# Hybrid decoder layer with a top-4-of-32 MoE: projection ahead of the down product, wide weight units up to pair 14, four biases in a row

## Chip, cores and metric

One core of one Trainium2 chip. The metric is the device time of one execution of the whole layer in microseconds (us), as the median of several runs. Everything is float32.

## The reference, cut to what matters

256 tokens of 1024 channels go through a mixer (attention, retention, gates), then a mixture of experts, then a gated projection of a second input `p`, then a norm. The change sits in the last two.

```python
logits = xf @ w_router + b_router                # 32 experts, top 4 a token, softmax over the 4
# for each expert e, on its tokens:
gu  = xb @ w_gate_up[e] + b_gate_up[e]           # 1024 -> 2048, even columns glu, odd lin
glu = jnp.minimum(gu[:, ::2], 7.0)
lin = jnp.clip(gu[:, 1::2], -7.0, 7.0)
act = glu * jax.nn.sigmoid(1.702 * glu) * (lin + 1.0)
y   = act @ w_down[e] + b_down[e]                # 1024 -> 1024, weighted and summed per token
# afterwards, on all tokens:
ple_gate = jax.nn.sigmoid(rms_norm(h, ple_norm) @ w_ple_gate)
h = h + ple_gate * (p @ w_ple_proj)              # p: 256 x 256, w_ple_proj: 256 x 1024
```

An expert has 12 MiB of weights, so the 32 experts have 384 MiB, and each byte is used once.

## The kernel before, in words

**Pairs.** The experts are worked through in 16 pairs (p = 0 to 15). Each expert of a pair has 64 places for its tokens, and the two stand side by side in the 128 columns of the stationary operand (`AB`), so that one expert's product fills half of TensorE's columns and the other's the other half, at the same time. Pair p on TensorE goes in this order:

1. the biases (`bias`, L1536): a product of a 32-row picker `ind` with 32 rows of `bgu`, one for each of the four gate_up banks (PSUM banks 4 to 7). The bias rows of bank 4+n lie on partitions 32n to 32n+31, so the four banks use four different row groups of the array;
2. gate_up (`gate_up_pair`, `piece`, L1596): 8 rows of products with 4 banks each, 128 instructions;
3. the scatter of the pair before into banks 0 to 3 (L1567);
4. eight transposes of the activations into banks 4 and 5 (`act_transposes`, L1645), which ScalarE copies to SBUF (L688, semaphore `at_saved`);
5. down into banks 6 and 7 (`down_wide` L1674, `down_pair` L1695, in pair 15 `down_last` L1710), two halves with the transposes of `comb` (L1555) between them;
6. the gather of the tokens of the next pair (`gather`, L1528) into banks 4 and 5, in two halves. VectorE multiplies each half by a gain and stores it as `xg` (`save_gathered`, L1169, semaphore `xg_saved`). The next gate_up reads `xg`, and its biases for banks 4 and 5 (n = 0, 1) may only be written once that bank's gather has been read.

In the kernel before the biases are spread: those of n = 2 and 3 first, then the first products into banks 6 and 7, then the bias of n = 0, its first product, the bias of n = 1, its first product. Thus the save of the second half of the gather is beside products.

**The ring of weights.** Weights come over one DMA queue (SyncE issues, L559) into a ring of 10 places of 2 MiB each (four `slot` tensors and `down_slot`, two places each). A narrow unit is 2 MiB, 16 KB per partition, and fills one place; a wide one is 4 MiB, 32 KB per partition, and fills two places that belong to one tensor. The list `STREAM` gives the order; a `None` behind a unit is the second place of a wide one. A unit is issued when the unit 10 places before it has been used (`ring_used`). `wide(p, kind)` says which are wide: gate_up of pairs 5 to 12, down of pairs 5 to 11. A wide gate_up takes its weight rows in another order, so the gather for a wide pair reads every fourth channel of `h` (`by_wide_rows`), and that for a narrow pair every second (`by_rows`). The activations of a pair with a wide down are transposed from every eighth column instead of every fourth. TensorE starts a wide gate_up in two steps of 4 rows, each of which waits for its two wide units (one per expert); a narrow one in four steps of 2 rows.

**The projection** `p @ w_ple_proj` needs neither experts nor mixer, and is done in pair 12 (`PROJ_PAIR`). Its weights and `p` (1.25 MiB together) take one ring place behind the gate_up of pair 12. `p` is transposed into bank 4 between the two halves of down (`p_transposes`, L1653), ScalarE copies that, and after down the 16 matmuls of `projection` (L1659) go into banks 4 to 7. ScalarE copies banks 4 and 5 out (`proj_act`), VectorE banks 6 and 7 (L1148, `proj_dve`). TensorE waits for `proj_act` before the gather, and for `proj_dve` before the biases of pair 13.

**The start.** Six throwaway matmuls (L1322, each two instructions) run on TensorE before the constants and the first half of `x` are there; then `x` is transposed (L1328) and the first product with weights comes (L1343).

Of the kernel before, what the change touches and what calls it, by code (L numbers as in the profile page):

```python
# [155 lines left out]

PROJ_PAIR = 12
WIDE_FROM = 5
def wide(p, kind="gu"):

    return WIDE_FROM <= p <= PROJ_PAIR if kind == "gu" else WIDE_FROM <= p < PROJ_PAIR


def rows_per(p):
# [5 lines left out]


def dn_steps(p):
    return DN_STEPS // 2 if wide(p, "dn") else DN_STEPS


STREAM = []
for _p in range(PAIRS):
    for _s in range(gu_steps(_p)):
        for _h in range(2):
            STREAM += [("gu", _p, _s, _h)] + [None] * wide(_p, "gu")  # L180
    if _p == PROJ_PAIR:
        STREAM.append(("proj", _p, 0, 0))
    for _s in range(dn_steps(_p)):
        for _h in range(2):
            STREAM += [("dn", _p, _s, _h)] + [None] * wide(_p, "dn")
OUTSIDE = ("gu", 0, 2, 1)
STREAM.remove(OUTSIDE)
PLACE = {unit: u for u, unit in enumerate(STREAM) if unit}
# [38 lines left out]
def build(nc, a, out):  # L227
    ctx = ExitStack()
    with ctx:
# [26 lines left out]

            return [s[:, 4096 * n:4096 * (n + 1)].rearrange("p (k n) -> p k n", k=KT) for n in range(2)]

        job_gu = halves(slot[2]) + halves(slot[3])
# [5 lines left out]
        def slot_of(kind, p, step=0, half=0):  # L265
            at = PLACE[kind, p, step, half] % RING
            assert (kind, p, step, half) != OUTSIDE
            return two_slots[(at - 1) % RING // 2] if kind != "proj" and wide(p, kind) else ring[at]
# [251 lines left out]
        def _(sp):  # L520
# [30 lines left out]
            def load_unit(u):  # L551

                kind, p, step, half = STREAM[u]
                e = 2 * p + half
                if wide(p, kind):
# [59 lines left out]
            for u in range(RING, N_UNITS):  # L615
                if STREAM[u] is None:
                    continue
                kind, p, step, half = STREAM[u]
                if p == PAIRS - 1 and (kind, step) in FINE:
                    if half == 0:  # L620
                        for v in (u, u + 1):
                            ring_used(sp, v - RING)
                        for s in range(len(FINE[kind, step])):
                            for v in (u, u + 1):
                                load_fine(v, s)
                    continue
# [10 lines left out]
                if kind != "proj" and wide(p, kind):  # L637
# [45 lines left out]
        def _(actE):  # L683
# [121 lines left out]
            for p in range(PAIRS):  # L805
                for n in range(GU):
                    sigmoid(p, n)
                for n in range(2):
                    save_activations(p, n)
                if p == PROJ_PAIR:  # L810
                    actE.wait_ge(p_transposed, 1)
                    copy(pT, bank[4][:, :].rearrange("p (k n) -> p k n", k=2)).then_inc(pT_saved, 1)
                    for n in range(2):
                        actE.wait_ge(proj_done, n + 1)
                        copy(proj[:, 0, 512 * n:512 * (n + 1)], bank[4 + n][:, :]).then_inc(proj_act, 1)


# [50 lines left out]
        def _(dve):  # L868
# [237 lines left out]
            def pair(p):  # L1106
# [30 lines left out]
                    pair_picker(p + 1)  # L1137
                if p == 0:
                    save_gathered(1, (0, 1))
                dve.wait_ge(ct_done, p + 1)  # L1140
                v.tensor_copy(combT, bank[5][:, 0:T]).then_inc(ct_saved, 1)  # L1141
                for n in range(DN):
                    dve.wait_ge(dn_done, DN * p + (n + 1))
                    v.tensor_copy(Y[:, CHUNK * n:CHUNK * (n + 1)], bank[6 + n][:, :]).then_inc(y_saved, 1)  # L1144
                if p == PROJ_PAIR:
                    for n in (2, 3):
                        dve.wait_ge(proj_done, n + 1)
                        v.tensor_copy(proj[:, 1, 512 * (n - 2):512 * (n - 1)], bank[4 + n][:, :]).then_inc(proj_dve, 1)  # L1148
                if 0 < p < PAIRS - 1:
                    save_gathered(p + 1, (4, 5))  # L1150

# [135 lines left out]
        def _(pe):  # L1287
# [30 lines left out]
                last.then_inc(unit_done, 1)  # L1318

            pe.wait_ge(s_zero, 1)  # L1320
            for i in range(6):
                mm(bank[7][:, 0:T], small[:, 0:P], small[:, 0:T], start=True, stop=True)  # L1322
            pe.wait_ge(s_cmain, 16)
            for t in range(TT):
# [259 lines left out]
            def gate_up_pair(p):  # L1584
# [14 lines left out]

                if p:  # L1600
                    pe.wait_ge(ind_made, p + 1)
                    pe.wait_ge(y_saved, DN * p)
                if p == PROJ_PAIR + 1:
                    pe.wait_ge(proj_dve, 2)
                if p:
                    for n in (2, 3):
                        bias(bank[4 + n], n, AB)
                pe.wait_ge(xg_saved, 2 * p + 1)
                for m in range(steps):
                    fine = ld_fine["gu", m] if p == PAIRS - 1 and ("gu", m) in FINE else None  # L1610
                    if not fine:
                        ring_landed(pe, "gu", p, m)
                    if p == 0 and m == GU_STEPS // 2:
                        pe.wait_ge(xg_saved, 2)
                    if m < steps - 1:
                        for j in range(r):
                            if fine:
                                pe.wait_ge(fine[j], 32)
                            for n in (2, 3, 0, 1):
                                if p and m == 0 and j == 0 and n < 2:  # L1620
                                    pe.wait_ge(xg_saved, 2 * p + n + 1)
                                    bias(bank[4 + n], n, AB)
                                last = piece(n, m, j)
                            if ("gu", p, m) in HALF and j == 0:
                                last.then_inc(half_used, 1)
                        last.then_inc(unit_used, 1)
                    if p == 0 and m == 1:
                        transpose_weights()
# [10 lines left out]

            def act_transposes(p, n):  # L1640

                pe.wait_ge(act_made, GU * (p + 1) if wide(p, "dn") else GU * p + 2 * (n + 1))
                for j in range(4):
                    columns = act[:, 4 * n + j::8] if wide(p, "dn") else act[:, 512 * n + j:512 * (n + 1):4]
                    last = nc.tensor.transpose(bank[4 + n][:, j * P:(j + 1) * P], columns, ident)  # L1645
                last.then_inc(at_done, 1)

            def p_transposes():

                pe.wait_ge(ld_tail["p"], 16)  # L1650
                for k in range(2):
                    for t in range(TT):
                        last = nc.tensor.transpose(bank[4][:, k * T + t * P:k * T + (t + 1) * P], prow[:, t, k * P:(k + 1) * P], ident)  # L1653
# [26 lines left out]
            def down_pair(p):  # L1680

                for q in range(DN_STEPS):
                    ring_landed(pe, "dn", p, q)
                    pe.wait_ge(at_saved, 2 * p + q + 1)
                    if q:
# [93 lines left out]
            for p in range(PAIRS):  # L1779
# [9 lines left out]
                if p < PAIRS - 1:  # L1789
                    act_transposes(p, 0)  # L1790
                    act_transposes(p, 1)
                else:
                    pe.wait_ge(jobs_made, 1)
                    n_jobs = pe.value_load(jobs_i[0:1, MAX_JOBS:MAX_JOBS + 1], min_val=0, max_val=MAX_JOBS)
                if p == PAIRS - 1:
                    down_last(p)
                elif wide(p, "dn"):
                    down_wide(p)
                else:
                    down_pair(p)  # L1800
                if p == PROJ_PAIR:
# [97 lines left out]
```

## Time and profile before

| | us |
|---|---|
| median of 3 runs | 1182.75 |
| lowest, highest | 1182.58, 1183.29 |
| the profiled execution, its own time | 1182.36 |
| its span, from the first to the last instruction | 1180.5 |
| TensorE (PE) matmul busy | 1161.8 |
| VectorE (DVE) busy | 276.6 |
| ScalarE (ACT) busy | 112.0 |

A PE that is busy 98% of the span is the first thing to see. The DMA queue of the weights is the second: the row of the 16 DMA engines' busy share shows 9 (90% and more) from the eighth slice of 29.5 us to the last but two. Pairs 2 to 4 take 54.3 us each, pairs 5 to 11 take 57.9 to 59.3, pair 12 takes 61.6, pairs 13 and 14 take 54.3 again, as measured from the last instruction of one gather to that of the next.

### The profile page before, as it was taken

What the parts mean: (1) busy time and instruction counts of PE and PEld (TensorE: products, weight loads), DVE (VectorE), ACT (ScalarE), POOL (GpSimd) and SP (SyncE); (2) the same over time, 40 slices, a digit from 0 to 9 for tenths busy, and PEclk for the clock granted to TensorE, in tenths of its full rate; (3) what the DMA queues carried; (4) which work ended last, traced back from release to release, by engine and by line L of the source; (5) the groups of instructions that cost most, each with busy time, mean ns of one, the idle gap of its engine ahead of it and who ended that gap; (6) DMA issues with size and microseconds to landing.
All of it is one profiled execution on the core that took longest, in us unless ns stands there. A gap on an engine that the chain in (4) does not pass through costs nothing.

```text
span 1180.5 us, 12289 instructions
## 1 busy us (share of the span) xinstructions
PE 1161.8 (98%) x5338; PEld 570.4 (48%) x5338; DVE 276.6 (23%) x735; ACT 112.0 (9%) x237; POOL 1.4 (0%) x8
## 2 busy tenths in 40 slices
PE   9999999999999999999999999999999999999997
PEld 8868886733343333343434444444444334434334
DVE  3124302333312121212121212121212111213124
ACT  1124410200000000000000000000000010000022
POOL 0000000000000000000000000000000000000000
PEclk9999999999999999999999999999999999999999
DMA  9833349399999999999999999999999999999980
GB/s 345 328 143 143 143 188 386 147 427 401 427 427 423 427 427 429 436 429 428 430 436 426 432 432 431 431 428 434 429 430 431 422 427 422 427 427 425 416 332 37
DMA packets 40088, 443.10 MB, mean 375 GB/s; under 512 B 5064, under 2 KB 9824, under 8 KB 19808
## 3 DMA queue, kind: packets, MB, share of 16 engines
q1 hardware_dynamic: 39696, 441.99, 89.2%
q8 instruction: 44, 0.72, 0.2%
q10 hardware_dynamic: 304, 0.28, 0.1%
q14 instruction: 12, 0.10, 0.0%
q0 software_dynamic: 32, 0.01, 0.0%
HBM read 441.22 MB, written 1.05 MB: 375 GB/s over the span
## 4 chain that ended last, share of the span: by engine, by line
PE 93%; DMA 5%; ACT 1%; DVE 0%; issue 0%; SPq 0%; DVEq 0%
PE bank L1596 34%; PE bank L1309 11%; PE bank L1695 10%; PE bank L1674 8%; PE bank L1528 8%; PE bank L1536 4%; PE bank L1567 4%; DMA slot<-in_w_down 3%; PE bank L1847 2%; PE bank L1452 2%; DMA down_slot<-in_w_down 2%; PE bank L1710 1%; PE bank L1317 1%; ACT gates L688 1%; PE bank L1343 1%; PE bank L1365 1%
## 5 line engine op out<-in xcount | busy, mean ns | idle before, releaser
L1596 PE MATMUL bank<-slot,gates 128*64 128x512 f32 x1648 | 430.1, 595 | 0.7 <-DMA slot<-in_w_gate_up 0.6
L1596 PEld LDWEIGHTS bank<-slot,gates 128*64 128x64 f32 x1648 | 135.6, 137 | 240.9 <-issue 231.8
L1596 PE MATMUL bank<-down_slot,gates 128*64 128x512 f32 x384 | 148.8, 594 | 0.0
L1094 DVE TENSOR_SCALAR xnT<-bank 128x256 f32<-128x256 f32 x64 | 27.2, 425 | 358.5 <-PE bank L1596 358.2
L1674 PE MATMUL bank<-slot,gates 128*64 128x512 f32 x320 | 99.1, 595 | 3.2 <-DMA slot<-in_w_down 1.3
L1695 PE MATMUL bank<-slot,gates 128*64 128x512 f32 x432 | 99.2, 595 | 2.1 <-ACT gates L688 2.1
L798 ACT ACTIVATE xnT<-xnT 128x256 f32<-128x256 f32 x64 | 26.6, 416 | 778.1 <-DVE xnT L1094 778.1
L1528 PEld LDWEIGHTS bank<-xnT,h 128*128 128x128 f32 x480 | 87.3, 267 | 11.8 <-issue 11.8
L1528 PE MATMUL bank<-xnT,h 128*128 128x128 f32 x480 | 90.0, 346 | 0.0
L1309 PE MATMUL bank<-xnT,slot 128*128 128x256 f32 x384 | 83.5, 379 | 0.0
L1309 PEld LDWEIGHTS bank<-xnT,slot 128*128 128x128 f32 x384 | 72.8, 190 | 10.3 <-issue 0.5
L1596 PEld LDWEIGHTS bank<-down_slot,gates 128*64 128x64 f32 x384 | 45.0, 137 | 61.1 <-issue 58.5
L1695 PEld LDWEIGHTS bank<-slot,gates 128*64 128x64 f32 x432 | 33.9, 137 | 57.5 <-issue 57.5
L1567 PE MATMUL bank<-branches,small 128*128 128x512 f32 x128 | 59.7, 605 | 0.0
L1674 PE MATMUL bank<-down_slot,gates 128*64 128x512 f32 x128 | 56.6, 595 | 1.0 <-ACT gates L688 1.0
L1674 PEld LDWEIGHTS bank<-slot,gates 128*64 128x64 f32 x320 | 31.5, 137 | 42.8 <-issue 42.8
L1536 PE MATMUL bank<-b_gate_up,xnT 32*64 32x512 f32 x256 | 50.8, 635 | 0.9 <-DVE branches L1144 0.9
L1144 DVE COPY branches<-bank 128x512 f32<-128x512 f32 x32 | 22.1, 692 | 103.3 <-PE bank L1695 47.7
L1141 DVE COPY small<-bank 128x256 f32<-128x256 f32 x16 | 6.8, 424 | 158.5 <-PE bank L1555 158.5
L1567 PEld LDWEIGHTS bank<-branches,small 128*128 128x128 f32 x128 | 22.8, 190 | 35.1 <-issue 34.6
L1169 DVE TENSOR_TENSOR gates<-bank,small 128x512 f32<-128x512 f32 x32 | 22.1, 692 | 70.2 <-PE bank L1528 66.6
L688 ACT ACTIVATE gates<-bank 128x512 f32<-128x512 f32 (+2 forms) x49 | 27.0, 585 | 78.8 <-PE bank L1645 59.4
(231 smaller groups left out, 765.0 us busy)
## 6 DMA issues: line engine op xcount, KB each, us to landing
slot<-in_w_gate_up SPq DMA_DIRECT2D x26, 4096.0 KB, 27.7
slot<-in_w_gate_up SPq DMA_DIRECT2D x44, 2048.0 KB, 17.1
slot<-in_w_down SPq DMA_DIRECT2D x25, 2048.0 KB, 21.4
slot<-in_w_down SPq DMA_DIRECT2D x10, 4096.0 KB, 26.1
down_slot<-in_w_gate_up SPq DMA_DIRECT2D x12, 2048.0 KB, 24.8
down_slot<-in_w_gate_up SPq DMA_DIRECT2D x6, 4096.0 KB, 25.0
down_slot<-in_w_down SPq DMA_DIRECT2D x4, 4096.0 KB, 26.1
slot<-in_w_gate_up SPq DMA_DIRECT2D x14, 1024.0 KB, 25.6
```

The source lines that it names most:

```text
L688: return nc.scalar.activation(o, i, ACT.Copy, scale=scale)
L798: nc.scalar.activation(ex[n % 2], glu[n % 2], ACT.Sigmoid, scale=ALPHA).then_inc(sig_done, 1)
L1094: v.tensor_scalar(glu[b], psum[:, 0:CHUNK:2], LIMIT, None, ALU.min).then_inc(clip_sem, 1)
L1309: last = mm(b[:, n * T:(n + 1) * T], w[:, k, c:c + P], src[:, k], start=(k == 0), stop=(k == tiles - 1))
L1452: last = mm(b[:, 0:c1 - c0], gates[:, k, tok(t)], W[3][:, k, c0:c1], start=(k == 0), stop=(k == KT - 1))
L1528: last = mm(bank[banks[n]][:, i * P:(i + 1) * P], h[:, t, columns(4 * n + i)], hot[:, t], start=(t == 0), stop=(t == TT - 1))
L1536: mm(b[c, :], ind[c32, c], bgu[c32, :], start=True, stop=False, skip_group_check=True)
L1567: return mm(bank[n][:, :], combT[:, tok(n // 2)], Y[:, 512 * (n % 2):512 * (n % 2 + 1)], start=False, stop=False, skip_group_check=True)
L1596: last = mm(bank[4 + n][c, :], xg[:, r * m + j, c], w[:, CHUNK * n:CHUNK * (n + 1)], start=False, stop=(m == steps - 1 and j == r - 1), sk ...
L1674: last = mm(bank[6 + n][c, :], actT[:, k, c], slot_of("dn", p, 0, half)[:, D * k + CHUNK * n:D * k + CHUNK * (n + 1)], start=(k == 0), sto ...
L1695: last = mm(bank[6 + n][c, :], actT[:, 4 * q + j, c], slot_of("dn", p, q, half)[:, D * j + CHUNK * n:D * j + CHUNK * (n + 1)], start=(q == ...
L1847: last = mm(gate_bank[n][:, 0:c1 - c0], hn3T[:, k, tok(t)], w_gate[k // 4][:, k % 4, c0:c1], start=(k == 0), stop=(k == KT - 1))
```

## The change

- `wide(p)` no longer knows kinds: gate_up and down are both wide in pairs 5 to 14. New are the wide down of pairs 12, 13 and 14 and the wide gate_up of pairs 13 and 14, and with the latter the gathers by wide rows that pairs 12 and 13 make for them.
- An empty place stands behind the projection's unit, so that the wide units behind it lie in one tensor each. The ring's later units fall on other places by it, and the buffers of a fallback path for crowded experts move to `slot0`.
- In pair 12 the transposes of `p` and the projection come between the transposes of the activations and down, in the order of banks 6, 7, 4, 5. They wait for ScalarE's copies of banks 4 and 5, and down waits for the copies of all four results.
- From pair 1 on the four biases are issued in a row (banks 6, 7, 4, 5; in pair 1 banks 4 to 7), each behind the wait for its own bank, and the products follow in the order of banks 4 to 7.
- Four throwaway matmuls at the start instead of six.

```diff
-def wide(p, kind="gu"):
-    return WIDE_FROM <= p <= PROJ_PAIR if kind == "gu" else WIDE_FROM <= p < PROJ_PAIR
+def wide(p):
+    return WIDE_FROM <= p < PAIRS - 1
...
     if _p == PROJ_PAIR:
-        STREAM.append(("proj", _p, 0, 0))
+        STREAM += [("proj", _p, 0, 0), None]
...
-            for i in range(6):
+            for i in range(4):
                 mm(bank[7][:, 0:T], small[:, 0:P], small[:, 0:T], start=True, stop=True)
...
                 if p:
                     pe.wait_ge(ind_made, p + 1)
-                    pe.wait_ge(y_saved, DN * p)
-                if p == PROJ_PAIR + 1:
-                    pe.wait_ge(proj_dve, 2)
-                if p:
-                    for n in (2, 3):
+                if p == 0:
+                    pe.wait_ge(xg_saved, 1)
+                else:
+                    for n in (0, 1, 2, 3) if p == 1 else (2, 3, 0, 1):
+                        if n < 2:
+                            pe.wait_ge(ct_saved, p)
+                            pe.wait_ge(xg_saved, 2 * p + n + 1)
+                        else:
+                            pe.wait_ge(y_saved, DN * (p - 1) + n - 1)
                         bias(bank[4 + n], n, AB)
-                pe.wait_ge(xg_saved, 2 * p + 1)
...
-                            for n in (2, 3, 0, 1):
-                                if p and m == 0 and j == 0 and n < 2:
-                                    pe.wait_ge(xg_saved, 2 * p + n + 1)
-                                    bias(bank[4 + n], n, AB)
+                            for n in range(GU):
                                 last = piece(n, m, j)
...
             def p_transposes():
                 pe.wait_ge(ld_tail["p"], 16)
+                pe.wait_ge(at_saved, 2 * PROJ_PAIR + 1)
...
-                        if p == PROJ_PAIR:
-                            p_transposes()
...
                     act_transposes(p, 1)
+                    if p == PROJ_PAIR:
+                        p_transposes()
+                        pe.wait_ge(ld_tail["ple_proj"], 16)
+                        pe.wait_ge(pT_saved, 1)
+                        for n in (2, 3, 0, 1):
+                            if n == 1:
+                                pe.wait_ge(at_saved, 2 * p + 2)
+                            projection(n)
+                        pe.wait_ge(proj_act, 2)
+                        pe.wait_ge(proj_dve, 2)
...
-                if p == PROJ_PAIR:
-                    pe.wait_ge(ld_tail["ple_proj"], 16)
-                    pe.wait_ge(pT_saved, 1)
-                    pe.wait_ge(ct_saved, p + 1)
-                    for n in range(4):
-                        if n >= 2:
-                            pe.wait_ge(y_saved, DN * p + n - 1)
-                        projection(n)
-                    pe.wait_ge(proj_act, 2)
```

VectorE's copies of the projection move with it, ahead of its copies of `combT` and of the down result in pair 12; ScalarE's wait for the new numbers of `proj_done`.

## Rows read from the trace of the kernel before

**Rows 1.** The page: DMA engines' busy share in 40 slices; the chain by engine.

```profile
DMA  9833349399999999999999999999999999999980
...
PE 93%; DMA 5%; ACT 1%; DVE 0%; issue 0%; SPq 0%; DVEq 0%
```

**Rows 2.** Busy time by stretch: us from:to, length, engines, TensorE clock, DMA share, GB/s.

```profile
36.50:224.00 187.50, 187.50 (x883) 147.47 (x882) 49.25 (x96) 46.01 (x97) 0.00 (x0) 1.00 0.50 194
287.30:893.10 605.80, 600.39 (x2728) 248.31 (x2725) 131.44 (x367) 29.17 (x64) 0.00 (x0) 1.00 1.00 430
980.35:1034.61 54.26, 53.97 (x262) 20.98 (x265) 11.44 (x30) 2.75 (x6) 0.00 (x0) 1.00 1.01 429
```

**Rows 3.** The chain of waits in pair 7 (wide): start, length, engine and line.

```profile
643.39 18.51 DMA slot<-in_w_down
...
661.99 7.09 PE bank L1674 x32
...
676.47 7.67 PE bank L1528 x32
```

**Rows 4.** The chain from pair 14 into pair 15 (narrow).

```profile
1084.90 3.97 PE bank L1528 x32
1088.87 1.02 PE bank L1536 x8
...
1093.77 1.00 PE bank L1536 x4
```

**Rows 5.** Two wide transfers, each with its issue and its time to landing.

```profile
L559 SPq DMA_DIRECT2D slot<-in_w_down x1: 328/328/328, 877.8 to 877.8; - x1
...
DMA to landing us min/median/max: 18.8/18.8/18.8
...
L559 SPq DMA_DIRECT2D down_slot<-in_w_gate_up x1: 328/328/328, 911.2 to 911.2; - x1
...
DMA to landing us min/median/max: 24.3/24.3/24.3
```

**Rows 6.** TensorE: down of pair 11 begins; gate_up's second step in pair 12 begins.

```profile
896.65 0.61 PE L1674 MATMUL bank<-down_slot,gates 128*64 128x512 f32 x1 [0.67 <-ACT gates L688]
...
935.84 0.59 PE L1596 MATMUL bank<-down_slot,gates 128*64 128x512 f32 x1
```

**Rows 7.** Pair 12: the chain of waits from the scatter on; last, one row of ScalarE's timeline.

```profile
953.87 0.61 ACT gates L688
...
954.61 7.09 PE bank L1695 x32
...
962.07 0.44 PE bank L1653 x4
...
969.52 7.06 PE bank L1659 x16
976.58 3.76 PE bank L1528 x32
...
971.47 0.60 ACT L688 ACTIVATE gates<-bank 128x512 f32<-128x512 f32 x1 [8.34 <-PE bank L1659]
```

**Rows 8.** Pair 12: VectorE saves the gather's second half; the first two biases.

```profile
918.82 0.69 DVE L1169 TENSOR_TENSOR gates<-bank,small 128x512 f32<-128x512 f32 x1 [3.04 <-PE bank L1528]
...
918.72 1.09 PE L1536 MATMUL bank<-b_gate_up,xnT 32*64 32x512 f32 x8
```

**Rows 9.** TensorE's timeline before pair 0, and the stretch behind it.

```profile
229.19 0.41 PE L1521 MATMUL bank<-xnT,cmain 128*128 128x32 f32 x2 [1.15 <-DVE xnT L1047]
229.53 2.32 PE L1536 MATMUL bank<-b_gate_up,xnT 32*64 32x512 f32 x16
...
229.88:233.30 3.42, 3.42 (x23) 1.81 (x12) 0.52 (x2) 1.25 (x1) 0.00 (x0) 0.50 0.96 412
```

**Rows 10.** TensorE's timeline at the start of the kernel.

```profile
1.08 4.58 PE L1322 MATMUL bank<-small 128*128 128x256 f32 x12 [1.08 <-POOL small L675]
...
7.94 7.19 PE L1343 MATMUL bank<-slot 128*128 128x256 f32 x32 [0.42 <-DMA slot<-in_w_in]
```

More of the change, by code:

```diff
@@ L172, in dn_steps @@
 def dn_steps(p):
-    return DN_STEPS // 2 if wide(p, "dn") else DN_STEPS
+    return DN_STEPS // 2 if wide(p) else DN_STEPS
 STREAM = []
@@ L179 @@
         for _h in range(2):
-            STREAM += [("gu", _p, _s, _h)] + [None] * wide(_p, "gu")
+            STREAM += [("gu", _p, _s, _h)] + [None] * wide(_p)
     if _p == PROJ_PAIR:
-        STREAM.append(("proj", _p, 0, 0))
+        STREAM += [("proj", _p, 0, 0), None]
     for _s in range(dn_steps(_p)):
         for _h in range(2):
-            STREAM += [("dn", _p, _s, _h)] + [None] * wide(_p, "dn")
+            STREAM += [("dn", _p, _s, _h)] + [None] * wide(_p)
 OUTSIDE = ("gu", 0, 2, 1)
@@ L257, in halves @@
             return [s[:, 4096 * n:4096 * (n + 1)].rearrange("p (k n) -> p k n", k=KT) for n in range(2)]
-        job_gu = halves(slot[2]) + halves(slot[3])
+        job_gu = halves(slot[0]) + halves(slot[3])
         job_dn = halves(down_slot)
@@ L267, in slot_of @@
             assert (kind, p, step, half) != OUTSIDE
-            return two_slots[(at - 1) % RING // 2] if kind != "proj" and wide(p, kind) else ring[at]
+            return two_slots[(at - 1) % RING // 2] if kind != "proj" and wide(p) else ring[at]
         h = h_t[:, :].rearrange("p (t n) -> p t n", t=TT)
@@ L554, in load_unit @@
                 e = 2 * p + half
-                if wide(p, kind):
+                if wide(p):
                     rows_of = gu_wide[e][:, step] if kind == "gu" else dn_wide[e][:, step]
@@ L636, in _ @@
                 ring_used(sp, u - RING)
-                if kind != "proj" and wide(p, kind):
+                if kind != "proj" and wide(p):
                     ring_used(sp, u + 1 - RING)
@@ L813, in _ @@
                     for n in range(2):
-                        actE.wait_ge(proj_done, n + 1)
+                        actE.wait_ge(proj_done, n + 3)
                         copy(proj[:, 0, 512 * n:512 * (n + 1)], bank[4 + n][:, :]).then_inc(proj_act, 1)
@@ L1139, in pair @@
                     save_gathered(1, (0, 1))
+                if p == PROJ_PAIR:
+                    for n in (2, 3):
+                        dve.wait_ge(proj_done, n - 1)
+                        v.tensor_copy(proj[:, 1, 512 * (n - 2):512 * (n - 1)], bank[4 + n][:, :]).then_inc(proj_dve, 1)
                 dve.wait_ge(ct_done, p + 1)
@@ L1144, in pair @@
                     v.tensor_copy(Y[:, CHUNK * n:CHUNK * (n + 1)], bank[6 + n][:, :]).then_inc(y_saved, 1)
-                if p == PROJ_PAIR:
-                    for n in (2, 3):
-                        dve.wait_ge(proj_done, n + 1)
-                        v.tensor_copy(proj[:, 1, 512 * (n - 2):512 * (n - 1)], bank[4 + n][:, :]).then_inc(proj_dve, 1)
                 if 0 < p < PAIRS - 1:
@@ L1601, in gate_up_pair @@
                     pe.wait_ge(ind_made, p + 1)
-                    pe.wait_ge(y_saved, DN * p)
-                if p == PROJ_PAIR + 1:
-                    pe.wait_ge(proj_dve, 2)
-                if p:
-                    for n in (2, 3):
+                if p == 0:
[7 more added lines that the diff above has]
+                            pe.wait_ge(y_saved, DN * (p - 1) + n - 1)
                         bias(bank[4 + n], n, AB)
-                pe.wait_ge(xg_saved, 2 * p + 1)
                 for m in range(steps):
@@ L1640, in act_transposes @@
             def act_transposes(p, n):
-                pe.wait_ge(act_made, GU * (p + 1) if wide(p, "dn") else GU * p + 2 * (n + 1))
+                pe.wait_ge(act_made, GU * (p + 1) if wide(p) else GU * p + 2 * (n + 1))
                 for j in range(4):
-                    columns = act[:, 4 * n + j::8] if wide(p, "dn") else act[:, 512 * n + j:512 * (n + 1):4]
+                    columns = act[:, 4 * n + j::8] if wide(p) else act[:, 512 * n + j:512 * (n + 1):4]
                     last = nc.tensor.transpose(bank[4 + n][:, j * P:(j + 1) * P], columns, ident)
@@ L1791, in _ @@
                     act_transposes(p, 1)
+                    if p == PROJ_PAIR:
+                        p_transposes()
[7 more added lines that the diff above has]
+                        pe.wait_ge(proj_dve, 2)
                 else:
@@ L1796, in _ @@
                     down_last(p)
-                elif wide(p, "dn"):
+                elif wide(p):
                     down_wide(p)
@@ L1800, in _ @@
                     down_pair(p)
-                if p == PROJ_PAIR:
-                    pe.wait_ge(ld_tail["ple_proj"], 16)
-                    pe.wait_ge(pT_saved, 1)
-                    pe.wait_ge(ct_saved, p + 1)
-                    for n in range(4):
-                        if n >= 2:
-                            pe.wait_ge(y_saved, DN * p + n - 1)
-                        projection(n)
-                    pe.wait_ge(proj_act, 2)
                 if 0 < p < PAIRS - 1:
```

## The prediction

> **What bounds the kernel now.** I read the page first. The span is 1180.5 us, the chain is 93% TensorE (PE) and 5% DMA, and the 16 DMA engines show 9 in every slice from the ninth to the 38th [rows 1]. So two things are full at once, and the busy share can't say which sets the end. The stretches say more: from 287 to 893 us the DMA share is 1.00 at 430 GB/s [rows 2]; no stretch can get weights faster than that. In pair 13 (pair 14 has the same) PE is busy 53.97 of 54.26 us, also beside a full DMA queue [rows 2].
>
> Which of the two comes last has to be read from the chain, pair by pair. In pair 7 it runs over a transfer of `w_down` (18.51 us, until 661.90) and from there into down [rows 3]; pairs 9 and 10 have the same step. The chain has no such step after pair 10, so I took the landings of single transfers for pairs 11 and 12. The last transfer for pair 11 was issued at 877.8 and landed 18.8 us later, at 896.6 [rows 5], and down of pair 11 began at 896.65 [rows 6], so landing and PE met there too. Four 4 MiB transfers further the last gate_up unit of pair 12 landed: 911.2 + 24.3 = 935.5 [rows 5]. A wide transfer is thus (935.5 - 896.6) / 4 = 9.7 us, 432 GB/s. PE begins the step that needs it at 935.84 [rows 6], 0.3 us after it came. From there to the end no landing is on the chain: PE alone sets the time.
>
> This gives the rule of the whole sum. Whatever PE saves up to 935.5 us is lost again at a landing, as long as the DMA stream keeps its times; whatever PE spends or saves after 935.5 counts in full, as long as the landings stay ahead of it.
>
> **Before 935.5: nothing.** The bias edit saves PE time in pairs 1 to 11, and every unit is then wanted earlier than it lands. Down of pair 11 still waits until 896.6, and gate_up of pair 12 until 935.5. Of the saving in pair 12 only 0.3 us stay (935.84 against 935.5). The DMA stream itself isn't moved: its units and their order are the old ones up to the projection's, and units are queued 18.8 and 24.3 us before they land while one takes 9.7 [rows 5], so an earlier issue only lengthens the queue.
>
> **Biases.** Before, each pair spends 1.02 us on the biases of two banks, then 1.00 on each of the others (two of these; the second stands in the rows) [rows 4]: 3.02 us. Two banks cost what one costs, so row groups overlap. All 16 instructions in a row stand once in this trace, before pair 0: 2.32 us with the clock at 0.50 for most of it [rows 9], about 1.0 to 1.2 at full clock. So four banks could cost 1.0. But the bias of bank 5 must wait for the second half of `xg`, which VectorE saves from 918.82 for 0.69 us [rows 8], until 919.51, with some 0.07 to PE; the biases began at 918.72 [rows 8]. Three biases fill that time, the fourth starts 0.86 us after the first and takes 1.0: 1.89 us until the first product. The saving is 3.02 - 1.89 = 1.13 us a pair. Bounds: 2.0 if the wait costs nothing, 0.7 if the drain between forms grows. Counted: 0.3 in pair 12 and 1.13 in 13, 14, 15, together 3.7 (2.4 to 6.3).
>
> **Wide gathers.** The gather ahead of a narrow pair takes 3.97 us [rows 4], that ahead of a wide one 7.67 [rows 3], with the same 32 instructions; all eight gathers ahead of pairs 5 to 12 show 7.66 or 7.67. PE does nothing else meanwhile. Pairs 12 and 13 now gather for wide pairs: 2 x 3.70 = +7.4 us, all of it behind 935.5. It is measured eight times, and I give it 0.1 to either side. The Trainium skill, SBUF — State Buffer, in the section on the DMA port swizzle, holds that an engine may stride over up to 4 fp32 for free, since a line has 16 bytes; the wide gather strides by just 4 fp32, and by that figure it would cost 3.97, and the whole sum would come out at 2.0 us faster than before. The trace disagrees with the figure; another sentence there, that each access to a new line pays, fits 7.67 against 3.97. I go by the row.
>
> The wide products themselves cost the same: down takes 7.09 + 0.37 + 7.02 = 14.48 us in a wide pair (661.99 to 676.47) [rows 3], and 954.61 to 969.52 in pair 12, less the 0.44 of `p`'s transposes, is 14.47 [rows 7].
>
> **Wide transfers.** 28 narrow units (dn 12, gu and dn of 13 and 14), 58.7 MB, go as 14 wide ones. At the 429 GB/s of a narrow stretch [rows 2] they take 136.9 us, at 432 136.0: the stream ends 1 us earlier. This hides behind PE and is worth 0, unless a landing is late. I checked each: with PE as summed here, dn 12 is wanted at 963.8 and lands at 935.5 + 2.9 (projection's 1.25 MiB) + 19.4 = 957.8; second step of gate_up 13: wanted 1001, lands 997; dn 13: 1020 and 1016; second step of gate_up 14: 1058 and 1055; dn 14: 1077 and 1074. The least cover is 3 us. The empty place takes one of ten out of the ring for one turn. Its first victim is dn 12's first unit, issued only when gate_up 12's first step is done (about 934.7), some 3.5 us before its turn at 938.4; if the queue ran dry there for 2 us, the 6 us of cover of dn 12 take it, but pair 14's landings would come within 1 us of PE.
>
> **Projection.** Before, from the end of ScalarE's first copy: down 954.61, the two matters of `p` inside and behind it, gather at 976.58 [rows 7]; PE never stands still. After: `p`'s transposes start at 954.6 (the same copy releases them), 0.44 plus 0.16 until the last result is there; ScalarE copies `pT` (0.61, and 0.14 until PE starts, as at 953.87 to 954.61 [rows 7]), 0.77 us in which PE has nothing; 7.06 us of projection; again a copy, of bank 5 (0.60 [rows 7]), 0.77 us; then down, 14.48. 954.61 + 0.60 + 0.77 + 7.06 + 0.77 + 14.48 = 978.29 against 976.58: +1.7 us. VectorE's copies of banks 6 and 7 run beside the products of banks 4 and 5. Queued behind PE's wait is down and all that follows; on VectorE the `combT` copy, which isn't wanted until 970, stands behind the two projection copies, done at 960. Nearest bounds: 0 if the copies overlapped, 3.5 if each handover cost twice as much.
>
> **Start.** Two throwaway matmuls fewer: four instructions of 12 in 4.58 us [rows 10]. The next thing waited for is the weights at 7.94 [rows 10], so the gain is 0. The idle time before 7.94 grows from 0.42 to about 1.0 us, though. After an idle of 1.15 us at 228 the clock stood at 0.50 from 229.88 to 233.30 [rows 9]. If the same happened here, PE, busy 187.50 of 187.50 us up to 224 [rows 2], would do 3.4 us of work at half speed: +1.7, and the DMA stream's start, which PE releases at 224, would shift by it. The stretch before 7.94 is filled with full transposes, that before 229.9 had products of 32 columns in it, so I take 0 as likelier. The Trainium skill, TensorE: Matmul & The Clock Gate, Part 1, says that the clock's rise varies from run to run by where it falls against the kernel's start, and that it goes by time at work, not by the number of matmuls; by that the loss could come in some runs and not in others.
>
> **Sum.** +7.4 (gathers) + 1.7 (projection) - 3.7 (biases) + 0 (transfers, start) = +5.4 us. The profiled execution took 1182.36, the median of the runs is 1182.75, and the terms are small against both: 1182.75 + 5.4 = 1188.2 us.
>
> **Rivals.**
> - *All four biases in one.* If the fourth bias doesn't wait, each of pairs 13 to 15 gains 0.9 more: 1185.6. For it: the 2.32 us in rows 9. Against: the end of the save at 919.51.
> - *The clock falls at 8 us.* 1188.2 + 1.7 = 1189.9. For: the idle of 1.0 us. Against: idles of 0.3 to 0.8 us elsewhere left the clock alone.
> - *Places, not bandwidth, pace the stream (the other side).* If a unit landed early whenever its place came free early, the savings of pairs 1 to 11 would carry through: 2.0 in pair 1 (no wait for `xg` there) and ten times 1.13, 13.3 us, and 0.8 in pair 12: 1188.2 - 14.1 = 1174.1. It decides at the first landing that PE waits for, 661.90: if that comes before 660, this is it. Against: a share of 1.00 over 606 us, and the queue of 18.8 us or more. For: SyncE spends most of its time waiting for PE.
> - *The wide edit does nothing for or against.* If the gathers of pairs 12 and 13 took less than 7.67 (other tokens, other banks free), say 3.97: 1180.8, no change. Against: eight equal rows. The stride figure of the Trainium skill's SBUF page amounts to this rival.
>
> **Chances.** Forecast as summed 0.66 (own range 1186.7 to 1189.5); one-bias rival 0.07; clock 0.15; places 0.05; cheap gathers 0.03; the rest, 0.04, for a landing that becomes late or a handover that costs more, 1190 to 1192. The range 1185.2 to 1191.2 leaves out the two on the fast side and a little above. A measurement of this kernel tells 0.2% (2.4 us) from no change: over 1185.1 is slower. Slower 0.87, same 0.07 (the cheap gathers, and half of the slack in the one-bias rival), faster 0.06.
>
> **What would show it.** Right: the gathers ahead of pairs 13 and 14 at 7.66; gate_up 12's second step still at 935.5; two idles of 0.8 us on PE around a projection at 956 to 963; the stretch from bias to first product 1.9 us instead of 3.0 spread; pairs 8 to 11 longer in waits on DMA by what the biases saved; weights landing 1 us earlier at the end, and no wait on them. Wrong: a landing of dn 7 before 660, a PE wait on DMA in pairs 13 to 15, a half-clock stretch near 8 us, or biases at 1.0 us.

## The result and the profile after

The changed kernel takes 1187.2 us (median of 8 runs, 1186.2 to 1189.4) against 1183.5 for the kernel before, run beside it (8 runs, 1182.6 to 1185.0). The ratio is 1.0031, with a 95% interval from 1.0022 to 1.0041: 2.6 to 4.9 us slower. The profiled executions are 4.97 us apart (1187.33 and 1182.36), their spans 4.9 (1185.4 and 1180.5). That is more than the medians' 3.7, mostly since the profiled execution of the kernel before was 1.1 us faster than its median; the chains below are those of these two executions.

The page of the changed kernel, the parts that answer to [rows 1], and two rows of its groups (line, engine, operation, count; then busy us, mean ns of one; then idle time before them and what ended it):

```profile
span 1185.4 us, 12288 instructions
...
PEclk9999999999999999989999999999999999999999
DMA  9833349499999999999999999999999999999961
...
PE 82%; DMA 16%; ACT 1%; issue 0%; DVE 0%; SPq 0%; DVEq 0%
...
L1596 PE MATMUL bank<-slot,gates 128*64 128x512 f32 x1664 | 426.9, 596 | 12.2 <-DMA slot<-in_w_gate_up 9.9
...
L1536 PE MATMUL bank<-b_gate_up,xnT 32*64 32x512 f32 x256 | 32.5, 634 | 0.0
```

The nines in the DMA row run from the ninth slice on in both kernels, not from the eighth. The biases (L1536) were busy 50.8 us before and are 32.5 now, and yet the kernel is slower. The chain tells where that went: 16% of it is now DMA instead of 5%. PE does less and waits more, and one new thing shows in PEclk, an 8 in the 18th slice.

Stretches of the changed kernel (columns as in [rows 2]), first the long one before 893 us, then pairs 13 and 14:

```profile
287.30:893.10 605.80, 588.03 (x2722) 252.06 (x2719) 131.94 (x369) 29.18 (x64) 0.00 (x0) 0.99 1.00 430
...
985.66:1042.22 56.56, 56.23 (x265) 24.64 (x267) 11.45 (x30) 2.75 (x6) 0.00 (x0) 1.00 1.00 431
1042.22:1095.08 52.86, 52.53 (x264) 20.94 (x267) 11.46 (x30) 2.75 (x6) 0.00 (x0) 1.00 1.00 426
```

In the long stretch PE is busy 12.4 us less than in [rows 2], while the stretch and the 430 GB/s are the same. That is the biases' saving of ten pairs, turned into waiting (ten times the 1.37 us found below would be 13.7; the stretch also holds a spell at half clock, which makes PE's busy time longer). Pair 13 takes 56.56 us (54.26 before), pair 14 52.86 (54.26 before).

The chain of the changed kernel from pair 11 on:

```profile
875.97 20.17 DMA slot<-in_w_down
896.23 7.09 PE bank L1675 x32
...
910.74 24.65 DMA down_slot<-in_w_gate_up
935.53 13.95 PE bank L1596 x64
...
953.59 0.61 ACT gates L688
954.33 0.64 PE bank L1654 x4
954.99 0.61 ACT slot L688
955.73 7.12 PE bank L1660 x16
962.88 0.61 ACT gates L688
963.53 7.09 PE bank L1675 x32
...
978.00 7.66 PE bank L1528 x32
985.66 1.95 PE bank L1536 x16
987.61 27.62 PE bank L1596 x128
...
1034.55 7.66 PE bank L1528 x32
...
1076.64 7.09 PE bank L1675 x32
```

Down of pair 11 and gate_up's second step of pair 12 wait for landings, as before; behind 935.53 the chain is PE alone, with two copies of ScalarE around the projection. The gathers at 978.00 and 1034.55 take 7.66 us (3.76 in [rows 7] for the first of them, 3.97 for a narrow one in [rows 4]), and all four biases 1.95 us, where [rows 4] has three stretches of 1.02, 1.00 and 1.00. Against the chain of before, pair 13 starts 5.3 us later, pair 14 7.6, pair 15 6.2, and the gate product at the end 4.8 (1149.31 against 1144.48).

### The profile page after: what moved, and what is told of

It is laid out like the page before. It is cut to its first block, busy times and chain, and to the rows that moved or that the text cites. A ratio compares the mean times of both kernels' runs of the same rounds, so it can differ in the third digit from the quotient of the medians.

```text
span 1185.4 us, 12288 instructions
## 1 busy us (share of the span) xinstructions
PE 1151.4 (97%) x5334; PEld 580.5 (49%) x5334; DVE 276.6 (23%) x735; ACT 112.0 (9%) x237; POOL 1.4 (0%) x8
## 4 chain that ended last, share of the span: by engine, by line
PE 82%; DMA 16%; ACT 1%; issue 0%; DVE 0%; SPq 0%; DVEq 0%
PE bank L1596 28%; PE bank L1675 12%; PE bank L1309 11%; DMA slot<-in_w_down 8%; PE bank L1528 7%; PE bank L1694 5%; DMA slot<-in_w_gate_up 3%; PE bank L1567 3%; PE bank L1847 2%; PE bank L1452 2%; PE bank L1536 2%; DMA down_slot<-in_w_gate_up 2%; DMA down_slot<-in_w_down 2%; PE bank L1709 1%; PE bank L1317 1%; PE bank L1343 1%
## 5 line engine op out<-in xcount | busy, mean ns | idle before, releaser
L1596 PEld LDWEIGHTS bank<-slot,gates 128*64 128x64 f32 x1664 | 139.9, 138 | 251.0 <-issue 251.0
L1596 PE MATMUL bank<-down_slot,gates 128*64 128x512 f32 x368 | 139.7, 593 | 1.3 <-DMA slot<-in_w_gate_up 1.3
L1528 PEld LDWEIGHTS bank<-xnT,h 128*128 128x128 f32 x480 | 94.7, 285 | 12.2 <-issue 12.2
L1528 PE MATMUL bank<-xnT,h 128*128 128x128 f32 x480 | 97.5, 362 | 0.0
L1675 PEld LDWEIGHTS bank<-slot,gates 128*64 128x64 f32 x480 | 44.9, 137 | 69.7 <-issue 68.2
L1675 PE MATMUL bank<-down_slot,gates 128*64 128x512 f32 x160 | 70.7, 595 | 1.4 <-DMA slot<-in_w_down 1.4
L1694 PEld LDWEIGHTS bank<-slot,gates 128*64 128x64 f32 x256 | 19.4, 137 | 32.8 <-issue 32.8
L1536 PE MATMUL bank<-b_gate_up,xnT 32*64 32x512 f32 x256 | 32.5, 634 | 0.0
```

Source lines behind the costliest of these rows:

```text
L1528: last = mm(bank[banks[n]][:, i * P:(i + 1) * P], h[:, t, columns(4 * n + i)], hot[:, t], start=(t == 0), stop=(t == TT - 1))
L1536: mm(b[c, :], ind[c32, c], bgu[c32, :], start=True, stop=False, skip_group_check=True)
L1596: last = mm(bank[4 + n][c, :], xg[:, r * m + j, c], w[:, CHUNK * n:CHUNK * (n + 1)], start=False, stop=(m == steps - 1 and j == r - 1), sk ...
L1675: last = mm(bank[6 + n][c, :], actT[:, k, c], slot_of("dn", p, 0, half)[:, D * k + CHUNK * n:D * k + CHUNK * (n + 1)], start=(k == 0), sto ...
L1694: last = mm(bank[6 + n][c, :], actT[:, 4 * q + j, c], slot_of("dn", p, q, half)[:, D * j + CHUNK * n:D * j + CHUNK * (n + 1)], start=(q == ...
```

## The experiments

All ratios are to the kernel before on the same chip, with 95% intervals. Differences to the changed kernel are taken to its median of 1187.2 us. Where an edit is given in words, they stand for the code.

### Narrow gate_up in pairs 13 and 14

```diff
 def wide(p):
-    return WIDE_FROM <= p < PAIRS - 1
+    return WIDE_FROM <= p <= PROJ_PAIR          # gate_up; down: wide_dn(p), WIDE_FROM <= p < PAIRS - 1
```

> The changed kernel, but gate_up is wide only up to pair 12 (down stays wide up to 14). Theory (the stride of the wide gather costs 3.7 us in each of two pairs, on PE's path): PE loses 7.4 us of its path, which by itself would end 2.7 us before the old kernel; the last landings then bind, some 0.8 us under the old kernel, 0.5 less for the wide down units: ratio to before 0.999, 5 us under the changed kernel. Rival (the loss comes from the ring's empty place or the projection, wide gate_up costs nothing): stays at 1.003.

Measured: 1.0041 (1.0027 to 1.0055), 1188.9 us. Not faster at all, though both gathers fell to 3.97 us (the second at 1032.37). The chain, then the timeline of PE, then a stretch of that kernel:

```profile
978.07 3.97 PE bank L1537 x32
...
1045.39 31.00 DMA down_slot<-in_w_down
1076.48 9.25 PE bank L1684 x32
...
1076.48 1.09 PE L1684 MATMUL bank<-slot,gates 128*64 128x512 f32 x1 [6.06 <-DMA down_slot<-in_w_down]
...
1074.05:1080.87 6.82, 4.39 (x12) 1.48 (x14) 0.00 (x0) 0.00 (x0) 0.00 (x0) 0.50 0.99 423
```

PE came to down of pair 14 at 1070.4 and stood still for 6.06 us, until the second wide unit of down had landed. In that idle time the clock fell to 0.50, and the first half of down took 9.25 us instead of 7.09. So the theory missed a wall: wide down units. A wide down can't start before all 8 MiB of it are there, a narrow one starts on the first 4. Down began at 1076.48, and at 1076.64 in the changed kernel. The old widths below, which differ from this kernel only in the down units of pairs 12 to 14, test that.

### Biases spread again

```diff
-    the four biases in a row ahead of the products
+    n = 2, 3 first, then n = 0 and n = 1 each ahead of its first product, as before
```

> The changed kernel with the biases spread among the first products as before. Theory: every pair up to 12 only waits less for its weights, pair 12 loses 0.3 us and pairs 13 to 15 lose 1.38 each: 4.4 us slower than the changed kernel, ratio to before 1.007. Rival (savings before pair 12 count too, 15 x 1.38): 20 us slower, ratio 1.02. Second rival (biases together save only the 1.07 us seen in their own stretch): 3.5 us slower.

Measured: 1.0067 (1.0054 to 1.0081), 1190.8 us, 3.6 us above the changed kernel by the medians. The profiles are 3.1 us apart (1188.5 and 1185.4), the gate product begins 3.1 later. The rival of 20 us is out. Between 4.4 and 3.5 us the runs don't decide, but the chain does, pair by pair: from the gather's end to the scatter 30.94 us with biases spread, 29.57 with biases in a row, 1.37 us. The profiles' 3.1 us fit it: with biases spread the second step of gate_up 12 began at 934.51, 1.0 us earlier than in the changed kernel (in that execution the clock had not fallen at 230 us), and from there to the gate product it takes 4.1 us longer, three times 1.37.

```profile
984.65 1.02 PE bank L1536 x8
...
1015.59 3.63 PE bank L1567 x8
```

### The projection behind down, all else as changed

```diff
-        p_transposes(); projection(n) for n in (2, 3, 0, 1)      # ahead of down
+        p_transposes() between the halves of down; projection(n) for n in range(4) behind it
```

> The changed kernel with the transposes of p and the projection back behind down, all else as changed. Theory (two handovers to ScalarE of 0.77 us each that nothing covers): 1.7 us faster than the changed kernel, ratio to before 1.0017. Rival (the earlier release of the projection's place helps the stream): the same or slower than the changed kernel.

Measured: 1.0081 (1.0067 to 1.0094), 1192.9 us: 5.7 us slower than the changed kernel (6.7 by the profiles), where 1.7 faster was expected. Both theory and sign missed; the rival, in which the earlier release of the place helps the stream, had the sign right. Two lines of PE's timeline and of a DMA's issue, and the stretches:

```profile
957.62 1.12 PE L1678 MATMUL bank<-slot,gates 128*64 128x512 f32 x2 [4.16 <-DMA slot<-in_w_down]
...
L559 SPq DMA_DIRECT2D slot<-in_w_gate_up x1: 328/328/328, 982.2 to 982.2; - x1
...
DMA to landing us min/median/max: 13.5/13.5/13.5
...
956.05:962.88 6.83, 5.26 (x14) 1.76 (x16) 0.00 (x0) 0.00 (x0) 0.00 (x0) 0.50 0.93 403
976.90:996.00 19.10, 19.10 (x83) 11.76 (x83) 4.55 (x12) 1.19 (x2) 0.00 (x0) 1.00 0.68 277
```

Three things come together, and no run parts them. Down of pair 12, now wide, lands at 957.5, and PE, with no projection to do first, waits 4.16 us for it. The clock falls in that wait. And the projection holds its place and the empty one until 982.2; the next wide gate_up unit can only be issued then, the last transfer before it had landed at 976.9, and the DMA share over 19 us is 0.68. In the changed kernel the same stretch has:

```profile
976.90:996.00 19.10, 19.10 (x94) 11.05 (x92) 3.86 (x11) 0.00 (x0) 0.00 (x0) 1.00 1.01 433
```

So the projection ahead of down, which costs 1.7 us where units are narrow (shown further down), gives more back beside wide units: it fills the wait for down's landing and frees the place 19 us earlier (962.9 against 982.2).

### Only the biases, in the kernel before

```diff
-    for n in (2, 3): bias(...)         # and n = 0, 1 among the first products
+    for n in (0, 1, 2, 3) if p == 1 else (2, 3, 0, 1): wait for its bank; bias(...)
```

> The kernel before with the four biases in a row in all pairs from 1 on, nothing else. Theory (landings bind on one side, 0.8 us of room between the last weights' landing and PE at the end): 0.8 us faster than before, ratio 0.9993, though PE's own work falls by 15 x 1.38 = 20 us. Rival (PE sets the time throughout): 20 us faster, 0.983. Second rival (only pairs 12 to 15 count): 4.4 us faster, 0.996.

Measured: 0.9989 (0.9980 to 0.9998), 1182.2 us: 1.3 us faster by the ratio, with 0.8 expected inside the interval, and both rivals out.

### The changed kernel with the old widths

```diff
-    gate_up and down wide in pairs 5 to 14
+    gate_up wide in pairs 5 to 12, down in pairs 5 to 11; the empty place stays
```

> The changed kernel with the old widths (gate_up wide to pair 12, down to pair 11); biases, projection, empty place and start as changed. Theory A, formed on the last runs (a wide down may start only when both its 4 MiB units are there, a narrow one starts on 4 MiB of 8, so with wide down units the landing of pair 14's down lies just under PE's time and holds PE whatever it saves): without them PE runs ahead until the next landings, some 0.8 us under before, ratio 0.999. Theory B (the wide gathers' 7.4 us are simply PE time, and the narrow gate_up run was slow for its empty place): slow again, 1.004.

Measured: 0.9991 (0.9982 to 1.0000), 1182.3 us, as theory A says; B is out. The widths are what makes the changed kernel slow: 1.0031 with them, 0.9991 without. The chain runs over PE up to pair 14, and then over a landing of gate_up in pair 15:

```profile
1069.00 7.10 PE bank L1703 x32
...
1076.86 34.70 DMA slot<-in_w_gate_up
1111.61 3.65 PE bank L1605 x16
```

Down of pair 14 starts at 1069.0 here, 7.6 us before the changed kernel's. No landing is on PE's path there, whereas the wide down units of the two kernels above landed at 1075.8 and 1076.4. Since narrow gate_up with wide down was slow (1.0041) and this one isn't, the wide down units are that wall.

### Narrow stride in the changed kernel

```diff
-    gather(gather_done, (4, 5), by_wide_rows if wide(p + 1) else by_rows)
+    gather(gather_done, (4, 5), by_wide_rows if wide(p + 1) and p + 1 < 13 else by_rows)
```

> The changed kernel in which the gathers for pairs 13 and 14 read every second channel instead of every fourth (the channels don't match the weights then; 32 instructions as before, only the stride changes). The first sum (7.4 us of PE time in full): 7.4 us faster than the changed kernel, ratio to before 0.997. Theory A: the gathers fall to 3.97 us, but down of pair 14 starts when its second wide unit lands, at about 1075.8 us instead of 1076.6, so 0.8 us faster at most, 1.002 to 1.003, and up to 1.5 us slower than the changed kernel if the idle time before it lets TensorE's clock fall.

The gathered channels don't match the weights in this kernel and the next, so their outputs aren't those of the layer; only the time is read.

Measured: 1.0037 (1.0023 to 1.0050), 1186.5 us; its interval overlaps that of the changed kernel, and 0.997 is out. The chain:

```profile
977.41 3.97 PE bank L1528 x32
...
997.25 19.08 DMA slot<-in_w_down
...
1030.93 24.34 DMA slot<-in_w_gate_up
1055.41 15.51 PE bank L1596 x64
...
1075.76 7.09 PE bank L1675 x32
```

Both gathers are cheap, and PE only meets the landings instead: of down 13 at 1016.4 and of gate_up 14 at 1055.4 (there after 4.71 us of waiting, with a half clock of 3.4 us behind it: 15.51 us for a step of 13.95). Down of pair 14 starts at 1075.76, 0.9 us ahead of the changed kernel. So the cost of the stride and the landings of wide units are two walls, one 0.9 us behind the other.

### Wide stride alone in the kernel before

```diff
-    by_wide_rows if wide(p + 1) else by_rows
+    by_wide_rows if wide(p + 1) or p + 1 in (13, 14) else by_rows
```

> The kernel before in which the gathers for pairs 13 and 14 read every fourth channel instead of every second (the channels don't match the weights; units stay narrow). Theory A: units are narrow and PE is last there, so both gathers count in full: 7.4 us slower than before, ratio 1.006. Rival (the cost is of wide pairs as such, not of the stride): no change.

Measured: 1.0060 (1.0046 to 1.0074), 1190.7 us; 7.1 us slower by the ratio, 7.4 by the medians. The two gathers on the chain:

```profile
977.53 7.34 PE bank L1528 x32
...
1035.17 7.66 PE bank L1528 x32
```

They took 3.76 [rows 7] and 3.97 us before, 7.3 us less together. (The span is 8.3 longer; the other 1.0 us was there before the first of them, at 977.53 against 976.58.) Every other instruction and every transfer is the same, so the stride of the stationary operand costs this, and where units are narrow it counts in full.

### Biases, and TensorE kept busy at 228 us

```diff
+            for i in range(2):
+                mm(bank[7][:, 0:T], ones, cmain[:, 0:T], start=True, stop=True)
             pe.wait_ge(sel_made, 2)
...
+    the four biases in a row in pairs 1 to 15, as in "Only the biases"
```

> The kernel before with the four biases in a row, and two throwaway products (1024 columns, 0.9 us) where TensorE waits 1.15 us for VectorE at 228 us. Theory: the clock doesn't fall at 229.9, pair 0 runs 1.7 us earlier, the down units that wait for its end are issued before the DMA queue is empty (it has a gap of some 1.2 us at 287), and as landings set the time after that, all shifts: 1 us faster than with the biases alone, ratio to before 0.998. Rival (the clock falls all the same, or the gap has another cause): as with the biases alone, 0.999.

Measured: 0.9985 (0.9976 to 0.9994), 1181.4 us. Faster than the kernel before (the interval leaves out 1), but not told apart from the biases alone. In its profile the clock didn't fall at 230 and pair 0's biases took 1.43 us instead of 2.32; but nor did it fall in six profiles without the filling (see the last section), so the theory is left open. The row of pair 0's biases, at full clock:

```profile
230.41 1.43 PE L1538 MATMUL bank<-b_gate_up,xnT 32*64 32x512 f32 x16
```

### The projection ahead of down, alone in the kernel before

```diff
+        p_transposes(); projection(n) for n in (2, 3, 0, 1)      # ahead of down; units stay as before
```

> The kernel before with p's transposes and the projection ahead of down, nothing else. Theory (two uncovered handovers to ScalarE, PE last from 935.5 us on): 1.4 to 1.7 us slower than before, ratio 1.0013. Rival (the place that comes free 14 us earlier helps as it does beside wide units, where a late projection cost 5.7 us): faster than before.

Measured: 1.0020 (1.0011 to 1.0029), 1185.1 us, 1.3 to 3.4 us slower; 1.7 is inside and the rival is out: the earlier release helps only beside wide units. The chain of that kernel:

```profile
955.18 0.64 PE bank L1652 x4
...
955.85 0.61 ACT slot L688
...
956.59 7.12 PE bank L1658 x16
...
963.73 0.61 ACT gates L688
...
978.85 3.97 PE bank L1528 x32
```

From the release of `p`'s transposes (955.18) to the gather it takes 23.67 us; in the kernel before 954.61 to 976.58 [rows 7], 21.97: 1.70 us.

### Biases in pairs 1 to 11, and in 12 to 15

```diff
+    together = 0 < p < PROJ_PAIR      # the one kernel
+    together = p >= PROJ_PAIR         # the other
```

> The kernel before with the four biases in a row only in pairs 1 to 11. Theory (landings set the time up to 935.5 us): PE saves 15 us of its own work and all of it becomes waiting for DMA; ratio 1.000. Rival (half of it carries through): 0.994.

Measured: 1.0003 (0.9994 to 1.0012). In the stretch from 287.3 to 893.1 PE is busy 587.22 us, 13.2 less than before, and nothing comes of it. The theory stands, the rival is out.

> The kernel before with the four biases in a row only in pairs 12 to 15. Theory: all that the edit brings alone comes from here, and it ends at the last landings: as with the edit in all pairs, 0.8 to 1.1 us faster than before, ratio 0.999. Rival (PE's 4.4 us in full): 0.996.

Measured: 1.0003 (0.9994 to 1.0012) too, where 0.999 was expected; no change is inside the interval, 0.9989 lies just below it, and the rival of 0.996 is out. Its profiled span is 1179.2 us, 1.3 under that of before, but its median isn't. Whether the last four pairs alone bring the 1 us stays open: it is as large as what these runs can tell.

### Four throwaway products at the start

```diff
-            for i in range(6):
+            for i in range(4):
```

> The kernel before with four throwaway products at the start instead of six. Theory: no change, 1.000. Rival (the longer idle time at 7 us lets the clock fall, or its rise comes later): up to 1.7 us slower, 1.0015.

Measured: 0.9998 (0.9989 to 1.0007). The idle time before the first weights is 0.95 us instead of 0.42 [rows 10], and the clock rose at 4.6 us as before. No change.

## Why the prediction was right, and where its terms were off

The direction, the path and the range held: slower, 1187.2 measured, 1188.2 forecast, inside 1185.2 to 1191.2. The forecast of +5.4 us lies above the interval of the runs (2.6 to 4.9). That the time came within 1.0 us of the forecast is in part luck: the old kernel ran at 1183.5 beside the changed one, not at the 1182.75 that the sum starts from, and this hid 0.7 us of a difference that was forecast 1.7 us too large. Point by point:

- *Nothing before 935.5.* Right. The second step of gate_up 12 began at 935.53; the saving of pairs 1 to 11 became 12.4 us of waiting in the long stretch, and alone it gave 1.0003. The rival of places that pace the stream is out: the landing of down 7 came at 661.5 (661.9 before), not before 660.
- *Wide gathers, +7.4.* The mechanism is right (twice 7.66, and 7.1 us by the runs where the stride alone was changed). The size is 0.2 us low: the gather of pair 12 took 3.76 us before and not 3.97, as [rows 7] show, so the two cost 3.90 + 3.69 = 7.6. The rival of cheap gathers is out. The Trainium skill's figure of 4 fp32 of free stride (SBUF — State Buffer, the section on the DMA port swizzle) would have put the kernel at 1180.8; the trace disagrees with it at 7.66 against 3.97.
- *Projection, +1.7.* Right as a price on PE: 1.70 us in the chain of the projection alone. The step left out what it gives: without it in front, the wide down of pair 12 and the held place cost 5.7 us more than its price (by the runs). This didn't touch the sum, since both came in one change, but a reader who had taken the terms one by one would have undone the wrong one.
- *Biases, -3.7.* The mechanism is right, the fourth waits for `xg`. In pair 13 of the changed kernel VectorE saved the second half from 985.70 for 0.69 us, and the weights of the fourth bias were loaded behind that, 0.92 us after the first three's:

```profile
985.59 0.22 PEld L1536 LDWEIGHTS bank<-b_gate_up,xnT 32*64 32x64 f32 x12
986.51 0.22 PEld L1536 LDWEIGHTS bank<-b_gate_up,xnT 32*64 32x64 f32 x4 [0.70 <-issue]
```

  The size is low. A pair saves 1.37 us, not 1.13: 1.07 in the biases' own stretch, 1.95 us against a forecast 1.89, and 0.30 in the products (27.62 against 27.92), which are now one block instead of three and which the sum put at nothing. With 0.3 in pair 12 that makes 4.4 instead of 3.7. The rival of one bias time (1.0 us) is out, and its price was too low as well: even in pair 0, whose wait is shorter, the four take 1.43 us at full clock, not 1.0 to 1.2.
- *Transfers, 0.* The size is right (the last expert weights landed at 1135.9, 1.1 us earlier than 1137.0). The cover was not: I had 3 us under down of pair 14, and it had 0.9. Two rows show it, of the changed kernel, the issue and its landing:

```profile
L559 SPq DMA_DIRECT2D down_slot<-in_w_down x1: 328/328/328, 1058.1 to 1058.1; - x1
...
DMA to landing us min/median/max: 17.7/17.7/17.7
```

  It landed at 1075.8, and PE began at 1076.64. I had it at 1074. Of the 1.5 us between, 0.3 is the projection's own transfer (935.4 to 938.6, 3.2 us instead of 2.9) and 0.9 a single wide one, landed 10.6 us after the one before it (987.2 and 997.8), for which no run gives a cause; the kernel before has one too, 5.9 us instead of 4.9 for a narrow unit landed at 988.7. The prediction feared a dry queue at the empty place instead; that didn't happen, as down 12's first unit was issued at 934.2 and landed 9.7 us behind the projection's. The thin cover didn't matter for the sum, since PE still came last. It matters for the undo: of the stride's cost 0.9 us would come back without it, where the expectation of the first experiment had 5.
- *Start, 0.* Right: idle for 0.94 us before 7.91, the clock stayed up, and 0.9998 alone.

The terms as measured on the chain, 7.6 + 1.7 - 4.4 = 4.9, give the 4.8 us by which the gate product is later in the profile. The 3.7 us between the medians are less than that. Executions of one kernel differ by 2 to 3 us here, and only one of each was profiled, so the rest stays open.

Two versions beat both kernels by a little: the kernel before with the biases in a row (0.9989), and that with TensorE kept busy at 228 us (0.9985). Their 15 pairs save PE some 20 us (15 times 1.37), and the time fell by 1 to 2, since landings set PE's time over most of the span.

## What to carry to other kernels

Where two resources are both full, find in the chain the last place where the one waits for the other. What the one saves ahead of it is worth nothing and what it spends behind it counts in full; and then look how far behind the path the other wall stands, since that, not the price of the cost you take away, is what an undo brings. A larger transfer that raises bandwidth by 1% also doubles what must have landed before the first product, and it asks the engine for another order of its operands: price both against the 1%. A step moved ahead of a waiting one can cost its own handovers and still pay by filling the wait and freeing its buffer; test edits that come together both alone and left out.

## What the runs showed of the hardware

- TensorE's clock fell to 1.2 GHz each time PE stood still for 4.2 to 6.5 us at a landing (eleven times in these profiles), ten times for 6.8 us and once for 3.4. Idle times of 1 to 2.1 us at landings between full products, about ten in each profile with the biases in a row from pair 1 on, left it alone. The changed kernel has such a fall in pair 5, since its PE now runs far ahead of the weights (timeline of PE, then the stretch):

```profile
525.48 1.98 PE L1596 MATMUL bank<-slot,gates 128*64 128x512 f32 x4 [5.95 <-DMA slot<-in_w_gate_up]
...
523.40:530.20 6.80, 4.72 (x12) 1.67 (x14) 0.00 (x0) 0.00 (x0) 0.00 (x0) 0.50 1.02 439
```

  The half clock costs PE 2.2 to 2.6 us (9.25 and 9.68 instead of 7.09 for half a down), and 1.6 in the shorter spell (15.51 instead of 13.95). In pair 5 later waits swallow it; with narrow gate_up and wide down it fell in pair 14, where nothing did.
- The idle of 1.15 us at 228 us, between products of 32 columns, is the same in all kernels but the filled one. The clock fell after it in seven profiles (among them the kernel before, the changed one, biases only, stride only) and not in six (among them old widths, narrow stride, biases from 12, four at the start). The first rise came between 4.0 and 7.3 us in these profiles. So a short idle time isn't a cause by itself, and a single profile can't tell a 1.7 us loss of this kind from none.
- The gather takes about twice as long when the fp32 of its stationary operand stand 16 bytes apart as when they stand 8 apart: 7.66 against 3.97 us for 32 instructions, with a weight load every 0.233 us instead of every 0.118. The activations' transposes, which read at 16 or 32 bytes, showed no such difference (in pairs 13 and 14 down followed the scatter by 1.2 us in either kernel).
- Two turns fewer from 128-row products to 32-row biases and back made the products 0.30 us shorter (27.62 against 27.92), an estimate of 0.15 us for each.
